# Picking an expert unit's token rows by one-hot products instead of DMA gathers

### What is the reference?

```python
D_MODEL, SEQ, N_EXPERTS, TOP_K, D_EXPERT, D_SHARED = 1024, 256, 64, 8, 256, 256

def swiglu(h, w_gate, w_up, w_down):
    return (jax.nn.silu(h @ w_gate) * (h @ w_up)) @ w_down

def moe_ffn(xf, w_router, router_bias, w_e_gate, w_e_up, w_e_down, w_s_gate, w_s_up, w_s_down):
    ...
    _, eidx = lax.top_k(masked, TOP_K)
    wts = jnp.take_along_axis(scores, eidx, axis=1)
    wts = wts / (wts.sum(-1, keepdims=True) + 1e-20) * ROUTED_SCALE
    routed = routed_experts(xf, eidx, wts, w_e_gate, w_e_up, w_e_down)
    return routed + swiglu(xf, w_s_gate, w_s_up, w_s_down)
```

### Which lines change?

In layer 1 the flipped token rows stay on chip (`KEPT`), in two buffers of 128 tokens. For each unit VectorE makes the one-hot of its rows' tokens (`last_places`, rows x tokens), which the products at the unit's end use as before, but now two units ahead and into one of five buffers. TensorE transposes it in two blocks (`last_turn`), and ScalarE copies the turned one-hot to `OHT`. In place of four transposes for each half of the unit's rows there are eight products, of the kept rows with the turned one-hot, that accumulate over the two blocks of tokens (`pick_rows`). The gathers of the 26 units and the clearing of their buffers are gone. The rows are still stored in DRAM, and the loop at the end still gathers from there. VectorE's part of the shared expert moves into the router stage, ahead of its wait for the last one-hot products there.

```diff
+        KEPT = (HTB, HTB[2:])
...
+            if l:
+                last_turn(pe, 0, 1)
             pe.wait_ge(ro["rk"], l * RO["rk"] + 3)
...
-                    nc.scalar.activation(HTB[n][:, half * 512:(half + 1) * 512], ps[FLIPPED[n][half]][:, :], ACT.Copy).then_inc(ro["hc"], 1)
+                    nc.scalar.activation(KEPT[l][n][:, half * 512:(half + 1) * 512], ps[FLIPPED[n][half]][:, :], ACT.Copy).then_inc(ro["hc"], 1)
...
             if l:
-                for s in range(2):
-                    ch.add(V.memset(XG[s], 0.0))
+                for t in range(NX):
+                    ch.add(V.tensor_scalar(CNT2[:, t * P:(t + 1) * P], cn("count", P), float(t * P), None, ALU.add))
...
+            if l:
+                last_shared_hidden(dve, l)
             dve.wait_ge(ro["hotm"], l * RO["hotm"] + n_t * HOT)
...
+            if l:
+                last_places(dve, 0)
+                last_places(dve, 1)
             ch.add(V.tensor_copy(IDX[:, 0:n, 0], r_tok[:, 0:n]))
...
-        OH = [arena(512, TX), arena(17408, TX)]
+        OH, OHT = [arena(16384 + TX * i, TX) for i in range(5)], [arena(512, TX), arena(17680, TX)]
...
+        def last_turn(pe, u, bank):
+
+            pe.wait_ge(un["dve"], after_last("dve", "one_hot", u))
+            for t in range(NX):
+                last = nc.tensor.transpose(ps[bank][:, t * P:(t + 1) * P], OH[u % 5][:, t * P:(t + 1) * P], ident)
+            last.then_inc(un["pe"], 1)
...
-            def fetch(u):
-                if u >= 3:
-                    rows_free(u)
-                pool.indirect_dma_start(XG[u % 3], None, hx[l], bass.IndirectOffsetOnAxis(ap=ids_of[:, u, 0:1], axis=0), bounds_check=TX - 1, oob_is_err=False).then_inc(x_got[u % 3], 16)
...
+            def pick_rows(s, half, freed=None):
+                for k in range(4):
+                    for t in range(NX):
+                        last = nc.tensor.matmul(ps[4][:, k * P:(k + 1) * P], KEPT[l][t][:, (4 * half + k) * P:(4 * half + k + 1) * P], OHT[s][:, t * P:(t + 1) * P],
+                                                start=(t == 0), stop=(t == NX - 1))
...
+            def turn(u):
+                pe.wait_ge(un["dve"], after_last("dve", "rows", u - 1))
+                last_turn(pe, u, 4)
+
             def flip_left(u):
-                pe.wait_ge(*rows_arrived(u))
-                if u:
-                    pe.wait_ge(un["dve"], after_last("dve", "rows", u - 1))
-                flip_rows(u % 3, 0, tl["pe"] if u == freed_by + 1 else None).then_inc(un["pe"], 1)
+                pe.wait_ge(un["act"], after_last("act", "turned", u))
+                pick_rows(u % 2, 0, tl["pe"] if u == freed_by + 1 else None).then_inc(un["pe"], 1)
 
             def flip_right(u):
                 pe.wait_ge(un["act"], after_last("act", "rows", u))
-                flip_rows(u % 3, 1).then_inc(un["pe"], 1)
+                pick_rows(u % 2, 1).then_inc(un["pe"], 1)
...
                     to_tokens(u - 2)
                 elif u == 0:
                     shared_down()
+                if u + 2 < U:
+                    turn(u + 2)
...
+            def turned(u):
+                act.wait_ge(un["pe"], after_last("pe", "turn", u))
+                if u >= 2:
+                    act.wait_ge(un["pe"], after_last("pe", "flip_right", u - 2))
+                nc.scalar.activation(OHT[u % 2], ps[1 if u == 0 else 4][:, 0:TX], ACT.Copy).then_inc(un["act"], 1)
...
                 copy_hidden(u % 2).then_inc(un["act"], 1)
+                if u + 2 < U:
+                    turned(u + 2)
...
+        def last_places(dve, u):
+
+            if u >= 5:
+                dve.wait_ge(un["pe"], after_last("pe", "combine", u - 5))
+            nc.vector.tensor_scalar(OH[u % 5], CNT2, r_tok[:, u:u + 1], None, ALU.is_equal).then_inc(un["dve"], 1)
...
                 hidden(u % 2).then_inc(un["dve"], 1)
+                if u + 2 < U:
+                    last_places(dve, u + 2)
                 if u:
                     rows_out(u - 1)
                 if u + 1 < U:
                     rows_in(u + 1)
-                if u:
-                    places(u - 1)
```

More of the change, by code:

```diff
@@ L1834, in build @@
                  "dve": (("silu", 0), ("hidden", 0), ("rows", 1), ("out", -1))}
-        LAST_STEPS = {"pe": (("gate_up", 0), ("flip_left", 1), ("down_left", -1), ("down_right", -1), ("flip_right", 1), ("flip_hidden", 0), ("combine", -2)),
-                      "act": (("sigmoid", 0), ("rows", 1), ("out", -1), ("hidden", 0)),
-                      "dve": (("silu", 0), ("hidden", 0), ("out", -1), ("rows", 1), ("one_hot", -1))}
+        LAST_STEPS = {"pe": (("gate_up", 0), ("flip_left", 1), ("down_left", -1), ("down_right", -1), ("flip_right", 1), ("flip_hidden", 0), ("combine", -2), ("turn", 2)),
+                      "act": (("sigmoid", 0), ("rows", 1), ("out", -1), ("hidden", 0), ("turned", 2)),
+                      "dve": (("silu", 0), ("hidden", 0), ("one_hot", 2), ("out", -1), ("rows", 1))}
         COUNT, total = {}, {"pe": 0, "act": 0, "dve": 0}
@@ L1840, in build @@
             for _eng, _steps in (STEPS if _l == 0 else LAST_STEPS).items():
-                for _u in range(-1, len(PLAN[_l].units) + 2):
+                for _u in range(-2, len(PLAN[_l].units) + 2):
                     for _name, _off in _steps:
@@ L2300, in acc @@
             return ps[m // 2][:, (m % 2) * TX:(m % 2 + 1) * TX]
-        def rows_arrived(u):
-            return x_got[u % 3], 16 * (uses(0, u % 3) + u // 3 + 1)
+        def last_turn(pe, u, bank):
[3 more added lines that the diff above has]
+            last.then_inc(un["pe"], 1)
         def weight_arrived(u):
@@ L2331, in ex_sync @@
                 sp.wait_ge(ro["hc"], l * RO["hc"] + 2 * n + 2)
-                sp.dma_start(hx[l][n * P:(n + 1) * P, :], HTB[n]).then_inc(ro[f"hs{n}"], 16)
+                sp.dma_start(hx[l][n * P:(n + 1) * P, :], KEPT[l][n]).then_inc(ro[f"hs{n}"], 16)
             sp.wait_ge(sh["gu"], l * SHN["gu"] + 2)
@@ L2371, in ex_pool @@
                 pool.wait_ge(ro[f"hs{n}"], l * RO[f"hs{n}"] + 16)
-            def rows_free(u):
-                pool.wait_ge(*rows_arrived(u - 3))
-                pool.wait_ge(un["pe"], after_last("pe", "flip_right", u - 3))
-            def fetch(u):
-                if u >= 3:
-                    rows_free(u)
-                pool.indirect_dma_start(XG[u % 3], None, hx[l], bass.IndirectOffsetOnAxis(ap=ids_of[:, u, 0:1], axis=0), bounds_check=TX - 1, oob_is_err=False).then_inc(x_got[u % 3], 16)
             def weigh(u):
@@ L2385, in weigh @@
                 pool.indirect_dma_start(SW[:, u:u + 1], None, wrow, bass.IndirectOffsetOnAxis(ap=ids_of[:, u, 1:2], axis=0), bounds_check=TX * TOPK - 1, oob_is_err=False).then_inc(y_out[u % 4], 16)
-            for u in range(3):
-                fetch(u)
             pool.wait_ge(*weights_kept)
@@ L2392, in ex_pool @@
             for u in range(U):
-                if u + 3 < U:
-                    fetch(u + 3)
                 if u + 4 < U:
                     weigh(u + 4)
-            s = U % 3
-            rows_free(U)
+            s = 0
+            pool.wait_ge(un["pe"], after_last("pe", "flip_right", U - 1))
             pool.indirect_dma_start(XG[s], None, hx[l], bass.IndirectOffsetOnAxis(ap=ids_of[:, U, 0:1], axis=0), bounds_check=TX - 1, oob_is_err=False).then_inc(tl["x"], 16)
@@ L2439, in ex_pe, with flip_rows @@
             pe.wait_ge(sh["hid"], l * SHN["hid"] + 2)
-            def flip_rows(s, half, freed=None):
+            def flip_rows(half):
                 for k in range(4):
-                    last = nc.tensor.transpose(ps[4][:, k * P:(k + 1) * P], XG[s][:, (4 * half + k) * P:(4 * half + k + 1) * P], ident)
-                    if freed is not None and k == 0:
-                        last.then_inc(freed, 1)
+                    last = nc.tensor.transpose(ps[4][:, k * P:(k + 1) * P], XG[0][:, (4 * half + k) * P:(4 * half + k + 1) * P], ident)
+                return last
+            def pick_rows(s, half, freed=None):
[3 more added lines that the diff above has]
+                                                start=(t == 0), stop=(t == NX - 1))
+                        if freed is not None and k == 0 and t == 0:
+                            last.then_inc(freed, 1)
                 return last
@@ L2469, in down, with combine @@
                 return last
-            def combine(s):
+            def combine(s, places):
                 for m in range(KD):
-                    last = nc.tensor.matmul(acc(m), YB[s][:, m * P:(m + 1) * P], OH[s], start=False, stop=False)
+                    last = nc.tensor.matmul(acc(m), YB[s][:, m * P:(m + 1) * P], OH[places], start=False, stop=False)
                 return last
+            def turn(u):
+                pe.wait_ge(un["dve"], after_last("dve", "rows", u - 1))
+                last_turn(pe, u, 4)
             def flip_left(u):
-                pe.wait_ge(*rows_arrived(u))
-                if u:
```

(40 more changed lines are left out.)

### Where does the old version spend its time?

One profiled execution on the slowest core, in us unless ns is written; L12 is line 12 of the kernel. 1 busy time (PEld: TensorE's weight loads), 2 busy tenths in 40 slices (PEclk: granted clock), 3 DMA queues, 4 the chain that ended last, 5 costly groups with the idle time before them and its releaser, 6 DMA issues.

```text
span 2502.0 us, 40297 instructions
## 1 busy us (share of the span) xinstructions
PE 2302.4 (92%) x16728; PEld 1288.7 (52%) x16728; DVE 921.5 (37%) x2021; ACT 528.4 (21%) x1087; POOL 146.3 (6%) x154
## 2 busy tenths in 40 slices
PE   7999999999999998998998799999979899968987
PEld 3466478644435433333333557688867544423344
DVE  1263476577526311111111624566552511101112
ACT  3354233200021111111111234333201011100111
POOL 0000000000000111111111000000000111111100
PEclk9999999999999999999999899999989899989999
DMA  8111000355306999999997811000477599999993
GB/s 339 42 43 43 34 3 3 119 207 213 151 34 260 424 418 419 396 418 403 411 421 291 360 66 60 35 3 3 162 290 290 201 395 422 422 414 417 412 422 146
DMA packets 67924, 601.22 MB, mean 240 GB/s; under 512 B 13214, under 2 KB 13342, under 8 KB 25760
## 3 DMA queue, kind: packets, MB, share of 16 engines
q1 hardware_dynamic: 50320, 556.67, 54.4%
q0 software_dynamic: 17424, 41.99, 4.3%
HBM read 590.20 MB, written 26.75 MB: 247 GB/s over the span
## 4 chain that ended last, share of the span: by engine, by line
PE 80%; DMA 8%; DVE 5%; issue 4%; ACT 3%; SPq 0%; DVEq 0%; POOLq 0%; POOL 0%; ACTq 0%
PE bank L2024 11%; PE bank L414 8%; PE bank L2453 8%; PE bank L345 6%; PE bank L2039 6%; PE bank L2467 4%; PE bank L1471 3%; PE bank L2473 3%; PE bank L425 3%; PE bank L498 3%; DMA ring<-in_wexp 2%; DMA arena<-in_wexp 2%; PE bank L1146 2%; PE bank L1135 2%; PE bank L575 1%
## 5 line engine op out<-in xcount | busy, mean ns | idle before, releaser
L2024 PE MATMUL bank<-ring,arena 128*32 128x512 f32 (+2 forms) x1248 | 300.1, 618 | 20.4 <-issue 18.3
L414 PE MATMUL bank<-normed,ring 128*128 128x512 f32 (+1 forms) x768 | 258.5, 491 | 13.2 <-DMA ring<-in_wst 13.2
L2453 PE MATMUL bank<-ring,arena 128*32 128x512 f32 (+2 forms) x832 | 195.7, 627 | 16.0 <-issue 15.1
L414 PEld LDWEIGHTS bank<-normed,ring 128*128 128x128 f32 x768 | 147.8, 193 | 116.5 <-issue 105.9
L2024 PEld LDWEIGHTS bank<-ring,arena 128*32 128x32 f32 (+2 forms) x1248 | 94.6, 132 | 158.9 <-issue 156.5
L345 PE MATMUL bank<-normed,ring 128*128 128x512 f32 (+1 forms) x416 | 160.6, 545 | 0.0
L2024 PE MATMUL bank<-branches,arena 128*32 128x512 f32 (+2 forms) x400 | 135.9, 608 | 6.9 <-issue 6.9
L2219 DVE TENSOR_TENSOR arena<-bank,arena 128x256 f32<-128x256 f32 x43 | 18.3, 425 | 327.8 <-ACT arena L2135 327.8
L2648 DVE TENSOR_TENSOR arena<-bank,arena 128x256 f32<-128x256 f32 x27 | 11.5, 425 | 304.8 <-ACT arena L2580 304.8
L345 PEld LDWEIGHTS bank<-normed,ring 128*128 128x128 f32 x416 | 78.5, 190 | 77.7 <-issue 75.3
L2039 PE MATMUL bank<-arena 128*32 128x512 f32 (+2 forms) x384 | 112.8, 597 | 5.4 <-DMA arena<-in_wexp 3.5
(11 more groups left out here) (485 smaller groups left out, 3672.3 us busy)
## 6 DMA issues: line engine op xcount, KB each, us to landing
ring<-in_wexp SPq DMA_DIRECT2D x87, 2048.0 KB, 18.3
ring<-in_wst SPq DMA_DIRECT2D x54, 2048.0 KB, 8.6
arena<-in_wexp SPq DMA_DIRECT2D x70, 1024.0 KB, 20.9
branches<-in_wexp SPq DMA_DIRECT2D x31, 2048.0 KB, 18.4
ring<-in_wexp SPq DMA_DIRECT2D x59, 1024.0 KB, 20.1
normed<-in_wexp SPq DMA_DIRECT2D x12, 2048.0 KB, 19.9
arena<-expert_rows SPq DMA_DIRECT2D x6, 2048.0 KB, 11.3
branches<-expert_rows SPq DMA_DIRECT2D x2, 2048.0 KB, 13.9
```

Source lines behind the costliest of these rows:

```text
L414: last = nc.tensor.matmul(bank[:, c0:], wg[:, k, i * P:(i + 1) * P], H[:, k, c0:], start=(k == 0), stop=(k == KD - 1))
L2024: last = nc.tensor.matmul(ps[2 + s][r0:r1, :], XT_[:, s, k * P + r0:k * P + r1], wt[:, k, :], start=(k == 0), stop=(k == KD - 1))
L2453: last = nc.tensor.matmul(ps[5][r0:r1, :], XT_[:, s, k * P + r0:k * P + r1], w[:, k, :], start=(k == 0), stop=(k == KD - 1))
```

### How fast was the old version?

| | |
|---|---|
| time, median of 3 runs | 2501.81 us (2496.07 to 2504.68) |
| the profiled execution: its own time | 2504.18 us |
| its span in the trace | 2502.0 us |
| granted TensorE clock, mean of the span | 0.966 |
| TensorE products busy | 2302.4 us (92%) |
| TensorE weight loads busy (they overlap) | 1288.7 us (52%) |
| VectorE busy | 921.5 us (37%) |
| ScalarE busy | 528.4 us (21%) |
| GpSimd busy | 146.3 us (6%) |
| DMA | 601.22 MB, mean 240 GB/s |

### What happened to the run time?

About level: a run takes 0.48% more time than it did.

| | before | after |
|---|---|---|
| median of 10 runs | 2499.61 us (2496.07 to 2504.68) | 2511.52 us (2507.43 to 2519.93) |
| ratio, 95% interval | | 1.0048 [1.0038, 1.0058] |
| span in the trace | 2502.0 us | 2510.6 us |
| granted TensorE clock, mean of the span | 0.966 | 0.980 |
| TensorE products busy | 2302.4 us (92%) | 2362.1 us (94%) |

The kernel got slower by 11.9 us, about 0.5%; a gain of about 12 us was forecast.

What follows compares the result with a forecast made beforehand. Transfers bound layer 1's expert stage, TensorE close behind: 506 us falls to 494 by transfers, a gain of 12, minus 4 for returning waits, plus 4 at the start: 12 us gained, near 2490 us, 8 in 10 between 2478 and 2506.

Steps and rivals of the forecast that it cites:

- the price of a product: Layer 1's expert stage, TensorE: each 128-column product costs a transpose's 0.164 us, adding 1.6 us a unit, 42 us in 26 units.
- The forecast's worst case: Layer 1's expert stage: products at 0.226 us add 68 us, more than TensorE's 61 idle; TensorE limits, about 2508 us.
- The saving on transfers: Layer 1's expert stage: removing 26 gathers from the stream of weights saves 17 of the software queue's 20 us.
- How the two limits meet: Layer 1's expert stage: 494 us by transfers, 487 by TensorE; buffers come free later, some waits return, 4 us charged.
- the 5 and the 4: Layer 1's expert stage: 5 us for three longer units after the last weights, 4 us for waits that return.
- the idle time that it was meant to use: Layer 1's expert stage: TensorE is busy 445 of 506 us, leaving 61 us idle for the added work.
- The gain at the start: Start of layer 1's expert stage: first gather's 4.97 us replaced by a comparison, two transposes and a copy; about 4 gained.
- The hand-overs: Experiments' rival, expert stage units: the new chain one-hot, turn, copy, product costs the time; no chance given.
- Weight slots that come free late: Experiments' rival, layer 1's expert stage: late-freed weight slots cost the time; no size or chance given.

### Why was the prediction wrong?

**The main cause.** The change was forecast to save 12 us and cost 11.9: TensorE's time per unit grew by 3.0 us, from 15.44 to 18.45, so TensorE became the limit of the stage that the transfers had set. Its waits for weights there fell from 54.0 us to 7.2. The new products are 2.8 of the 3.0 us, and turning the one-hot the other 0.2. With half of the products left out and everything else kept, the kernel took 2483.58 us instead of 2511.52. With the gathers left out and spare transposes in place of the whole one-hot chain, so that the unit came to 18.49 us, it took 2518.07 us, no less than the change itself.

**The step that failed: the price of a product.** The forecast charged each new 128-column product what a transpose costs, 0.164 us, and so 1.6 us a unit. Eight products take 1.98 us in the trace, 0.2475 us each; a transpose among four takes 0.59 / 4 = 0.147. The warning stood in the profile before: the products that combine a unit's results are eight in the source and 16 records in the chain, 3.46 us together, so that a 256-column product costs 0.43 us and not the 0.226 got by dividing by records. The forecast's worst case, at 0.226 a product, rested on the same wrong count; at 2.6 us a unit and 2508 us it still came short of the 3.0 measured, with the right consequence.

The Trainium skill (FP8 and Floating Point Precision, TensorE Precision Notes) says that true float32 takes four passes through the array, and another of its pages (TensorE: Matmul & The Clock Gate, Part 2) that one column enters per cycle; an estimate from both is 4 x 256 / 2.4 GHz = 0.427 us. The trace agrees at 256 columns (3.46 / 8 = 0.433 us). At 128 columns the same estimate gives 0.213 us and the trace shows 0.2475.

With half of the products left out, a block of four took 1.09 us, so four more cost 1.98 - 1.09 = 0.89 us, or 0.22 each. What a block takes beyond that, about 0.2 us, comes once per block in these two runs; what it consists of is not shown.

**The saving on transfers was about right, a little low.** The forecast put 17 us on the removed gathers and kept 3 us of the software queue's time for the small picks of weights. Leaving 23 of the 26 gathers out of the old kernel, with TensorE's work unchanged, saved 19.3 us (2498.17 to 2478.85). The queue's share then fell from 4.8% to 0.3%, so the picks hold next to nothing.

**How the two limits meet was about right at the forecast's own price.** At 1.6 us more a unit the forecast took 9 us off the saving on transfers, 5 for longer units at the end and 4 for waits that return. Measured were 8.7: without 23 of the gathers the kernel gained 19.3 us, and with spare transposes that lengthen the unit by 1.5 us besides, 10.6 (2489.86 against 2500.5). Whether the 5 and the 4 are each right is not shown. Time without gathers, each beside before in the same comparison (the runs with transposes, and the first, keep the gathers of three units at the start):

| TensorE's unit | time, difference to before |
|---|---|
| 15.44 us: gathers only left out | 2478.85 us, -19.3 |
| 16.66 us: half of the new products | 2483.58 us, -14.6 |
| 16.96 us: 22 transposes | 2489.86 us, -10.6 |
| 17.62 us: 28 transposes | 2497.37 us, -0.8 |
| 18.45 us: the change | 2511.52 us, +11.9 |
| 18.49 us: 36 transposes | 2518.07 us, +17.6 |

The first 1.2 us a unit, 30 us over 25 units, cost 4.7 us, because TensorE fills time in which it had waited for weights (38.5 us of such waits in the first row, 18.0 in the second). From 16.96 to 17.62, 16 us over 25 units cost 10. From there to the change, 21 us cost 12.7, and to 36 transposes, 22 us cost 18.4. So even here the stage does not follow TensorE one for one; the waits for weights went on shrinking, from 18.3 us at 16.96 over 10.5 at 17.62 to 7.2 in the change.

Nor does the longer of the two limits alone set the time. With 28 transposes a unit and all gathers kept the kernel took 2510.3 us, and with 23 gathers left out 2497.37: the gathers still cost 12.9 us, although TensorE was busy for 480.05 of 506 us with them.

**Where the idle time went.** From the first gate product to the end of the last products the stage went from 503.9 to 514.3 us, 10.4 more. The 25 units in it added 25 x 3.0 = 75 us. Waits for weights gave back 54.0 - 7.2 = 46.8 us. That leaves 18, and the clock accounts for them. Before, ten blocks of products at the start and behind waits ran longer than the same blocks elsewhere, by 20 us together, at granted clocks of 0.62 to 0.82. For example, a block of gate and up products took 9.13 us behind a wait of 11.06, at a granted clock of 0.77, where 7.00 at a clock of 1.00 is usual:

```profile
2196.09 11.06 issue
2207.15 9.13 PE bank L2453 x64
```

After, such losses are about 2 us, and the granted clock of the stretch rose from 0.94 to 1.00. So the change did use the idle time that it was meant to use, and asked for 10 us more than there was.

**The gain at the start failed too.** About 4 us were forecast, for the first gather's wait. From the rows' tokens being known to the first gate product the kernel before takes 9.3 us and the changed one 11.8, a loss of 2.5. The gather is off the path, but the first unit's two blocks of eight products run at a granted clock of 0.50 and take 3.72 and 3.79 us instead of 1.98 each; the blocks of four transposes that they replace took 1.10 and 1.11 there. The whole span grew by 8.6 us in the profiled pair. That is the stage's 10.4 and the start's 2.5, less 4.3 us by which the profiled execution of after reached the end of the routing earlier. The kernel before and the five experiments built on it are alike up to that point, and their profiled executions reach it anywhere from 1966.6 to 1972.3 us, so the 4.3 us need no cause in the change.

**The hand-overs are not a cause.** The one-hot's turn, its copy and the five one-hot buffers stay whole in the run with half of the products, which is faster than before. In the changed kernel TensorE waits 1.3 us in all in front of the transposes that turn the one-hots. Weight slots that come free late show as its waits for weights, and those are 7.2 us in all.

### What carries over to other kernels?

Before pricing an operation, count how many records of the trace one call in the source makes: busy time divided by records is not the price of a call. Replacing a transfer by arithmetic pays only up to the idle time of the engine that takes it over, and where two limits lie close together the sign of the result hangs on that one price. A stand-in of known length on that engine, such as a repeated transpose, measures the curve; its own length has to be read from the trace too.

### What was not expected of the hardware?

Transposes of 128x128 cost less apiece in longer runs, which write the same four places again: four took 0.59 us, 11 took 1.35, 14 took 1.68 and 18 took 2.12, so each one more costs 0.11 us and not 0.147. Float32 products of 128 columns do so too: a block of four took 1.09 us and one of eight 1.98, 0.27 and 0.25 us each, more than half of the 0.433 us of one with 256 columns. And about 18 of the 65 us that TensorE regained in this stage were not waits but slow products, most of them behind waits, at granted clocks of 0.62 to 0.82.
